# One stage for all eight samples, with the prompt's output projection streamed between its steps

## The edit

The two calls of `sample_attention` become one stage for all eight samples. Scores and windows exist twice (`s_sel`, `s_win`, `s_cmp`); the second half's scores lie in ring slot 2 (`scores1`). The K pages of all samples (`k0` to `k3`) are loaded one after the other into the four slots, ahead of anything else. The scores of both halves are made first, through two PSUM banks, and ACT copies them to SBUF; the penalty is then one DVE instruction in SBUF for each half.

`w_out` leaves the ring: it is loaded by SP into parts of the arena that held keys and queries, after `turned_tokens_read`, and into z where the mLSTM's values and the keys were. A new class `PromptOutput` holds the prompt's part of the output projection as 68 steps (4 steps of four transposes, 64 steps of one K tile's product) on banks 5 to 7; `OUT_PLAN` says how many steps stand at each named place between the samples' instructions. ACT and DVE take the results at the same places. `output_projection` keeps the samples' tile alone, and the mix stage goes. The copies of the window buffers go from ahead of `win0` to ahead of `w1_4` in the second half. The buffer of the memory input (`memx`) moves to another part of the arena.

```diff
 ORDER = ["in4", "qk0", "qk1", "in0", "in3", "in2", "in1", "cmpw", "cmp0", "cmp1", "cst"] + [f"cmp{b}" for b in range(2, DB)]
-for _g in range(2):
-    ORDER += [f"k{2 * _g}", f"k{2 * _g + 1}"] * (_g == 0) + [f"win{_g}", f"v{2 * _g}", f"v{2 * _g + 1}"]
-    ORDER += ["k2", "k3"] * (_g == 0)
-ORDER += ["w_out0", "w_out1", "wkv", "wqo", "mc0", "mc1"] + [f"w1_{i}" for i in range(8)] + [f"w2_{i}" for i in range(8)]
+ORDER += ["k0", "k1", "k2", "k3", "w_out", "scores1", "win0", "v0", "v1", "win1", "v2", "v3"]
+ORDER += ["wkv", "wqo", "mc0", "mc1"] + [f"w1_{i}" for i in range(8)] + [f"w2_{i}" for i in range(8)]
...
+for _n, _at in (("win1", 0), ("v2", 1), ("v3", 3)):
+    SLOT[_n] = _at
+for _i, _n in enumerate(ORDER[ORDER.index("wkv"):]):
+    SLOT[_n] = (2, 0, 1, 3)[_i % 4]
...
-GATHERED = [f"cmp{b}" for b in range(1, DB, 2)] + [n for g in range(2) for n in (f"k{2 * g}", f"v{2 * g}", f"v{2 * g + 1}")]
+GATHERED = [f"cmp{b}" for b in range(1, DB, 2)] + ["k0", "k2", "v0", "v1", "v2", "v3"]
...
+                if n == "w_out":
+                    sp.wait_ge(turned_free, 1)
+                    sp.wait_ge(ctp_st, 16)
+                    sp.wait_ge(kv_st, 16 * KV_STORES)
+                    for c in range(2):
+                        at, w = CH_AT[f"w_out{c}"]
+                        src = din["wst"][bass.ds(l, 1), at:at + P * w].rearrange("a (p w) -> (a p) w", p=P)
+                        if c == 0:
+                            sp.dma_start(ropf[:, 0:w], src).then_inc(w_out_ld[0], 16)
+                            continue
+                        src = src.rearrange("p (k n) -> p k n", k=KT)
+                        sp.dma_start(z[:, 0:4, ZV:ZV + 512], src[:, 0:4]).then_inc(w_out_ld[1], 16)
+                        sp.dma_start(z[:, 0:4, ZK:ZK + 512], src[:, 4:8]).then_inc(w_out_ld[1], 16)
+                    continue
+                if n == "w1_4":
...
+        def w_out(c, k):
+            return ropf[:, 512 * k:512 * k + 512] if c == 0 else z[:, k % 4, (ZV, ZK)[k // 4]:(ZV, ZK)[k // 4] + 512]
+        class PromptOutput:
+            BANKS = (5, 6, 7)
+            ITEMS = [("mix", 0), ("mix", 1), (0, 0), ("mix", 2), (0, 1), ("mix", 3), (0, 2), (0, 3)] + [(1, t) for t in range(TP)]
+            def __init__(self, plan):
+                self.tp, self.mixed, self.prod, self.added = [sem(f"pout_{n}") for n in ("turned", "copied", "products", "added")]
+                self.steps = [(i, q) for i, (c, _) in enumerate(self.ITEMS) for q in range(1 if c == "mix" else KT)]
+                self.upto, n = {}, 0
+                for label, steps in plan:
+                    n = min(n + steps, len(self.steps))
+                    self.upto[label] = n
+                self.at = {"pe": 0, "act": 0, "dve": 0}
+            def order(self, i):
+                kind = self.ITEMS[i][0] == "mix"
+                return sum((c == "mix") == kind for c, _ in self.ITEMS[:i + 1])
+            def done_with(self, pe, i):
+                pe.wait_ge(self.mixed if self.ITEMS[i][0] == "mix" else self.added, self.order(i))
+            def step(self, pe, i, q):
+                c, t = self.ITEMS[i]
+                bank = ps[:, self.BANKS[i % 3], :]
+                if q == 0 and i >= 3:
+                    self.done_with(pe, i - 3)
+                if c == "mix":
+                    for k in range(4):
+                        ins = nc.tensor.transpose(bank[:, k * P:k * P + P], z[:, t, ZO + P * k:ZO + P * k + P], ident)
+                    ins.then_inc(self.tp, 1)
+                    return
+                if q == 0:
+                    pe.wait_ge(w_out_ld[c], 16 * (c + 1))
+                if q == 4 and c == 0:
+                    pe.wait_ge(self.mixed, t + 1)
+                rows = z[:, t, ZQ + P * q:ZQ + P * q + P] if q < 4 else mixT[:, q - 4, t * P:t * P + P]
+                ins = nc.tensor.matmul(bank, rows, w_out(c, q), start=(q == 0), stop=(q == KT - 1))
+                if q == KT - 1:
+                    ins.then_inc(self.prod, 1)
+            def pe(self, pe, label):
+                while self.at["pe"] < self.upto[label]:
+                    self.step(pe, *self.steps[self.at["pe"]])
+                    self.at["pe"] += 1
+            def ended(self, i, label):
+                return i < len(self.ITEMS) and max(n for n, (j, _) in enumerate(self.steps) if j == i) < self.upto[label]
+            def act(self, act, label):
+                while self.ended(self.at["act"], label):
+                    i = self.at["act"]
+                    if self.ITEMS[i][0] == "mix":
+                        t = self.ITEMS[i][1]
+                        act.wait_ge(self.tp, t + 1)
+                        nc.scalar.copy(mixT[:, :, t * P:t * P + P],
+                                       ps[:, self.BANKS[i % 3], :].rearrange("p (k t) -> p k t", k=4)).then_inc(self.mixed, 1)
+                    self.at["act"] += 1
+            def dve(self, dve, label):
+                while self.ended(self.at["dve"], label):
+                    i = self.at["dve"]
+                    c, t = self.ITEMS[i]
+                    if c != "mix":
+                        dve.wait_ge(self.prod, self.order(i))
+                        half = x[:, t, 512 * c:512 * c + 512]
+                        nc.vector.tensor_tensor(half, ps[:, self.BANKS[i % 3], :], half, ALU.add).then_inc(self.added, 1)
+                    self.at["dve"] += 1
+        OUT_PLAN = [("scored", 2)]
+        for hb in range(2):
+            OUT_PLAN += [(("before", hb), 5), (("best", hb), 6), (("biased", hb), 6), (("short", hb), 4), (("turned", hb), 3),
+                         (("values", hb), 2), (("rows", hb), 4)]
+        OUT_PLAN += [("end", 8)] + [(("last", n), 8) for n in range(8)]
...
+        s_sel = [qkf[:, 0:PAST + NS], ring[:, SLOT["scores1"], 0:PAST + NS]]
+        s_win = [qkf[:, 2080:2080 + WIN + NS], qkf[:, 3784:3784 + WIN + NS]]
...
+                for hb in range(2):
+                    for i in range(2):
+                        arrived(pe, f"k{2 * hb + i}")
+                    for c in range(4):
+                        n = 4 * hb + c
+                        if n >= 2:
+                            pe.wait_ge(rc, n - 1)
+                        for b4 in range(4):
+                            at = 2048 * (b4 % 2) + 512 * c
+                            ins = nc.tensor.matmul(ps[rows[b4], SCORE[n % 2], :], qblk[:, 4 * hb + b4, :],
+                                                   slot(f"k{2 * hb + b4 // 2}")[:, at:at + 512], start=True, stop=True)
+                        ins.then_inc(ss, 1)
+                out.pe(pe, "scored")
+                for hb in range(2):
+                    wl = slot(f"win{hb}")
+                    out.pe(pe, ("before", hb))
+                    pe.wait_ge(pc_ok, hb + 1)
+                    nc.tensor.matmul(ps[:, SHORT, IMP_AT], cs("grp"), s_cmp[hb][:, 0:NC_S], start=True,
+                                     stop=True).then_inc(im, 1)
+                    pe.wait_ge(rc, 7 + hb)
+                    arrived(pe, f"win{hb}")
                     for b4 in range(4):
-                        at = 2048 * (b4 % 2) + 512 * c
-                        ins = nc.tensor.matmul(ps[32 * b4:32 * b4 + 32, 2 + c, :], qblk[:, 4 * hb + b4, :],
-                                               slot(kl[b4 // 2])[:, at:at + 512], start=True, stop=True)
-                    ins.then_inc(ss, 1)
-                arrived(pe, wl)
-                for b4 in range(4):
-                    ins = nc.tensor.matmul(ps[32 * b4:32 * b4 + 32, 1, :], qblk[:, 4 * hb + b4, :],
-                                           slot(wl)[:, 512 * b4:512 * b4 + 512], start=True, stop=True)
-                ins.then_inc(sw, 1)
-                pe.wait_ge(pc_ok, 1)
-                pe.wait_ge(cp, 1)
-                nc.tensor.matmul(ps[:, 0, 256:256 + NC_S], cs("grp"), s_cmp[:, 0:NC_S], start=True,
-                                 stop=True).then_inc(im, 1)
-                for i, (src, n) in enumerate(tiles):
-                    if i == 1:
-                        pe.wait_ge(ex, 2)
-                    if i == 6:
-                        pe.wait_ge(ex, 3)
-                    if i % 4 == 0:
+                        ins = nc.tensor.matmul(ps[rows[b4], SCORE[hb], :], qblk[:, 4 * hb + b4, :],
+                                               wl[:, 512 * b4:512 * b4 + 512], start=True, stop=True)
+                    ins.then_inc(sw, 1)
+                    out.pe(pe, ("best", hb))
...
+                    by_block = s_sel[hb][:, 0:PAST].rearrange("p (j s i) -> p j s i", j=16, s=32)
+                    bias = rep[:, 0:32].rearrange("p (o s i) -> p o s i", o=1, i=1).to_broadcast([P, 16, 32, 4])
+                    link(nc.vector.tensor_tensor(by_block, by_block, bias, ALU.add))
+                    nc.vector.tensor_reduce(st(hb, 8), s_sel[hb], AX.X, ALU.max, negate=True).then_inc(ms, 1)
+                    out.dve(dve, ("best", hb))
+                    out.dve(dve, ("biased", hb))
...
```

(44 more changed lines are left out.)

332 lines of the change are left out of this document (171 added, 161 removed).

## The program it belongs to

```
xp, xs: prompt and samples, normed and multiplied by one w_in
a = NSA attention: 8 query heads, 2 kv heads of 64; three parts, gated:
      compressed keys, the 8 best blocks of 64 past tokens, a window of 512
b = mLSTM (4 heads of 128)
x = x + concat(a, b) @ w_out            # MIX_W = 1024 rows, 1024 columns
x = x + cross_attn(rms_norm(x), memory)
x = x + square(relu(rms_norm(x) @ w1)) @ w2
```

```
imp   = sum over the group's heads of the compressed probabilities, by block
top   = the 8 best of 32 (+1) blocks, the first and the current forced
p_s   = softmax(q . k over the chosen blocks);  o_s = p_s @ v
```

## Where the time went without the edit

| | us |
|---|---|
| median of 3 runs | 2735.3 (2727.46 to 2738.63) |
| the profiled execution, its own time | 2730.66 |
| span of the profile | 2728.7 |
| PE busy | 2394.2 (88%) |
| PEld busy | 1518.9 (56%) |
| DVE busy | 863.3 (32%) |
| ACT busy | 488.9 (18%) |

### Its profile

One profiled execution on the slowest core, in us unless ns is written; L12 is line 12 of the kernel. 1 busy time (PEld: TensorE's weight loads), 2 busy tenths in 40 slices (PEclk: granted clock), 3 DMA queues, 4 the chain that ended last, 5 costly groups with the idle time before them and its releaser, 6 DMA issues. The chain is left out here.

```text
span 2728.7 us, 32037 instructions
## 1 busy us (share of the span) xinstructions
PE 2394.2 (88%) x11130; PEld 1518.9 (56%) x11130; DVE 863.3 (32%) x2282; ACT 488.9 (18%) x1178; POOL 153.7 (6%) x277
## 2 busy tenths in 40 slices
PE   6999999936867999999979999999378679999997
PEld 5646776523343888644456467765243448885443
DVE  2544436822144111000035444368132541110000
ACT  2202323600013111000032032245000321110000
POOL 0000122020000000000000001220200000000000
PEclk9999997966977999999989999979578779999999
DMA  5122244136111121120032133351341121122100
GB/s 201 64 69 97 85 126 148 40 92 232 62 55 61 69 86 62 75 92 31 0 144 76 64 99 99 106 168 33 122 187 62 54 93 62 62 93 75 62 31 39
DMA packets 79373, 237.27 MB, mean 87 GB/s; under 512 B 13690, under 2 KB 55995, under 8 KB 68483
## 3 DMA queue, kind: packets, MB, share of 16 engines
q1 hardware_dynamic: 60258, 180.08, 18.4%
q0 software_dynamic: 12544, 41.96, 4.9%
q10 hardware_dynamic: 6432, 13.36, 1.4%
HBM read 223.29 MB, written 20.40 MB: 89 GB/s over the span
## 5 line engine op out<-in xcount | busy, mean ns | idle before, releaser
L333 PE MATMUL ps<-hT,ring 128*128 128x272 f32 x2560 | 589.8, 393 | 0.9 <-DVE hT L492 0.9
L333 PEld LDWEIGHTS ps<-hT,ring 128*128 128x128 f32 x2560 | 486.5, 190 | 102.1 <-ACT hT L445 1.4
L2021 PE MATMUL ps<-ring,arena 128*128 128x512 f32 (+1 forms) x1280 | 472.4, 595 | 2.2 <-DVEq L234 2.2
L333 PE MATMUL ps<-ring,hT 128*128 128x512 f32 (+6 forms) x1408 | 398.4, 493 | 0.0
L2021 PEld LDWEIGHTS ps<-ring,arena 128*128 128x128 f32 (+1 forms) x1280 | 199.9, 174 | 273.7 <-issue 273.7
L333 PEld LDWEIGHTS ps<-ring,hT 128*128 128x128 f32 (+1 forms) x1408 | 194.8, 166 | 194.2 <-issue 184.0
L677 PE MATMUL ps<-ring 128*128 128x256 f32 x1024 | 253.0, 389 | 0.5 <-issue 0.5
L546 DVE TENSOR_TENSOR x<-ps,x 128x512 f32<-128x512 f32 x48 | 33.2, 692 | 575.2 <-PE ps L2021 451.3
L677 PEld LDWEIGHTS ps<-ring 128*128 128x128 f32 x1024 | 187.1, 192 | 48.1 <-issue 25.3
L1985 DVE TENSOR_SCALAR arena<-ps 128x272 f32<-128x272 f32 x64 | 28.3, 442 | 405.9 <-PE ps L333 405.9
L260 POOL DMA_DIRECT2D ring<-in_cx x128 | 69.2, 540 | 1481.1 <-issue 1481.1
(11 more groups left out here) (346 smaller groups left out, 2042.4 us busy)
## 6 DMA issues: line engine op xcount, KB each, us to landing
ring<-in_wst SPq DMA_DIRECT2D x54, 2048.0 KB, 8.6
ring<-in_cx SPq DMA_DIRECT2D x128, 128.0 KB
ring<-in_cx POOLq DMA_DIRECT2D x128, 128.0 KB, 2.3
ring<-in_kx POOLq DMA_DIRECT2D x128, 64.0 KB, 2.1
ring<-in_kx SPq DMA_DIRECT2D x128, 64.0 KB, 1.8
ring<-in_mkv SPq DMA_DIRECT2D x4, 2048.0 KB, 7.6
out_win_s<-in_win SPq DMA_DIRECT2D x16, 508.0 KB, 10.0
ring<-in_cT SPq DMA_DIRECT2D x2, 2048.0 KB, 7.7
```

Of the source, the lines that this page charges most:

```text
L333: ins = nc.tensor.matmul(bank[rows, 0:n], a, b, start=(m < groups), stop=(m >= len(mms) - groups))
L2021: ins = nc.tensor.matmul(ps[g * NS:g * NS + w, bank(half, t), :], hf[:, 8 * c + f, t * P:t * P + w], wt[:, f, :], start=(c == 0 and f < gr ...
```

## Forecast, written ahead of the run

PE was taken to idle in the samples' stages, waiting for late K pages and DVE/ACT chains, while the output projection had independent work. 132.4 us per layer saved 131.8 in all: 2603.5 us, 8-in-10 range 2578 to 2645.

## Measured

Faster: a run takes 4.8% less time than it did.

The changed kernel takes 2600.2 us (median of 4 runs, 2598.3 to 2605.1), the kernel before beside it 2731.4 (2725.8 to 2738.6): a ratio of 0.952, interval 0.949 to 0.955. The profiled execution has a span of 2598.8 us where it was 2728.7, and PE's share of busy time went from 88% to 91%, at a mean granted clock of 0.94 where it was 0.915.

A forecast was written before the change was run, and what follows sets the result against it.

The forecast's parts named there:

- step 5: PE's wait for the first window cache, landing at 567: 5.7 us, plus 2 of low clock; together 7.7, bounds 0 and 16.
- rival c: K2's page issue on GpSimd is slowed beside att2's DVE work: 42 us back per layer, 2688 us; chance 0.06.
- Steps 1, 2 and 8: In the samples' stage: time to the first product 3.2 us; short scores of both halves 2.2; last add, drain and meeting 1.0.
- Step 3: The 32 score products of both halves, ACT copying each bank and keeping up: 10.1 us, bounds 7 and 14.
- Step 4: The stream on PE: 64 one-K-tile steps at 0.858 us, 54.9, and 4 steps of four transposes, 2.5.
- Step 6: The samples' own PE work between the stream's steps: 16.4 us per half, 32.8 for both.
- Step 7: DVE and ACT work between window scores and exponentials, about 9 us, covered by 11 or 12 stream steps, under 2 to spare.
- Sum: Per layer: stage 114.4 us, merge 6.2, samples' turn 2.05, output stage 9.7; 132.4 for 200.1 and 196.5 before.
- my test: Wrong if the stage lasts over 130 us in either layer, or a stage outside grows by more than 3 us.
- (a): Loads behind w_out later, or ACT pacing scores: 8.3 + 4 us per layer, 2628 us; upper part of the forecast's 0.74.
- (b): The stream covers less; PE still waits at each chain of the samples, only page and window waits go: 2648 us; chance 0.10.
- (d): Stream and 32-column products in turns keep PE at the lower clock, making the kernel slower: 2803 us; chance 0.03.

The follow-up runs named there:

- second execution: The changed kernel itself, unaltered, measured and profiled again as the measure for its neighbours: 2596.2 us, 0.9506 of the kernel before.
- (1): Against the changed kernel, w_out's second half is loaded behind the first window cache instead of ahead of it: 2590.6 us, 0.9505 of the kernel before.
- (3): Changed kernel with w_out's second half behind the first window cache, and GpSimd issuing V0 only when that cache has landed: 2587.0 us, 0.947 of the kernel before.
- thin cover: Against the changed kernel, four stream steps instead of twelve between window scores and transposes in each half, the eight behind everything: 2602.5 us, 0.954.

## Review

### Why the prediction came true, step by step

The time was forecast at 2603 us and is 2600, and the mechanism is the one forecast: no wait for pages, the stream over the chains, one wait for the window. That the stage's length came out within 0.3 us is luck in part: 3.7 us too little in step 5 and 0.9 in step 2 stand against 2.0 and 2.4 too much in steps 3 and 6 and 1.0 of step 8 that lies outside.

- *Loads.* K2 and K3 came as forecast, in 49.9 us and by 506, no wait. The doubt about GpSimd beside att2 (rival c) fell: its K2 takes the same time beside att2 as beside idle engines. The rule that the Trainium skill states in "SBUF — State Buffer", section "SBUF: two separate sides" (VectorE in a two-port mode keeps GpSimd from writing descriptors), did not bite in this pair of runs; whether any instruction of att2 runs in such a mode the traces don't tell.
- *Steps 1, 2 and 8.* 3.29 us for 3.2; 3.1 for 2.2, at the lower clock (1.9 in the second execution, at the full one). Step 8's drain and meeting, 0.92 us, stand behind 651.1, where PE's last product ends, and so not in the 114.2 us.
- *Step 3.* 8.1 us for 10.1 (543.34 to 551.45). ScalarE's copies never hold PE by more than 0.5 us.
- *Step 4.* 64 steps of 0.858 hold wherever the clock is full: 3.43 us from one group of eight records to the next (572.48 to 575.91).
- *Step 5, the term that was mis-sized.* 8.48 us of wait, in the second execution 9.91, for 5.7, and 2.9 of low clock for 2.0 (window scores 1.94 for 1.06, the twelve steps behind them, from 567.40 to 579.34, 11.94 for some 9.9). The landing was right within 1.5 us (565.5 for 567), but by luck: the first issue came at 548.09 and not 551.5, and the landing took 17.4 us from there (18.9 in the second execution) and not 15.5. PE was earlier, at 557.0 and not 561.3: steps 2 and 3 by 1.1, att2's end by 3.2. I had priced the landing by delay after issue; what sets it, by edits (1) and (3), is 6 MB and V0 through full DMA engines.
- *Step 6.* The samples' own instructions, added up between the stream's, are 15.2 us in each half, 30.4 for 32.8.
- *Step 7, wrong in its margin.* "Under 2 us to spare" counted only the steps ahead of the first transposes. The long exponential is first needed by the seventh transpose, behind four more steps: it ends at 575.94 (the end of the first row below), that transpose stands at 583.01; in half 1 it ends at 619.36 for 624.42. So 7.1 and 5.1 us, and the thin cover shows the same.

```profile
575.75 0.19 ACT L1836 ACTIVATION_READ_ACCUMULATOR arena<-arena,stat 128x1 f32 x1
...
619.17 0.19 ACT L1836 ACTIVATION_READ_ACCUMULATOR ring<-ring,stat 128x1 f32 x1
```
- *Sum.* Stage 114.2 us for 114.4 (114.6 in layer 1); from there to the first square 22.0 us, for 6.2 + 2.05 + 9.7 and the 4.4 of hand-over that were there before. Layer 0 saves 68.2 us for 67.7, layer 1 64.6 for 64.1.
- *Outside.* Not at rest: my test said wrong if another stage grew by more than 3 us, and att2 took 3.3 us more in layer 1 (98.5 for 95.3), and 3.2 less in layer 0 (95.2 for 98.5). Its work is the same; the granted clock rose sooner or later. The windows of att2 in layer 0, before and after:

```profile
460.00:480.00 20.00, 20.00 (x88) 9.78 (x86) 15.85 (x57) 10.09 (x40) 1.97 (x2) 0.50 0.89 322
480.00:500.00 20.00, 20.00 (x118) 10.77 (x115) 16.89 (x55) 11.96 (x38) 0.00 (x0) 0.84 0.35 105
```
```profile
460.00:480.00 20.00, 20.00 (x97) 9.75 (x94) 16.51 (x60) 10.59 (x42) 6.51 (x12) 0.60 0.29 86
480.00:500.00 20.00, 20.00 (x133) 11.35 (x134) 19.01 (x62) 13.94 (x45) 6.90 (x12) 1.00 0.30 85
```
  The layers cancel. That it is chance and not the page issues beside it the other traces show: with K2 and K3 issued beside att2 it lasts between 94.8 and 98.7 us (eight traces, two layers each), without them, in the two runs with pages late, 98.4 three times and 95.2. The test was too tight for that. The second half of layer 0 is 2.7 us longer (from the first square, 635.2 for 632.4). From that square to the last product of the prompt's compression in layer 1 it is 1055.8 us before, 1058.7 in this execution, 1064.7 in the second of the same kernel, and 1052.5 to 1058.5 in the variants, so a few us there are chance as well.
- *Rivals.* Of (a), ScalarE does not pace the scores, and the window's wait is 2.8 to 4.2 us longer than forecast, of the 8.3 that it allowed. (b) is nearest to the run with the stream behind everything: forecast 2648, measured 2661, since in layer 0 the second window, and in both layers the clock, came on top. (d) fell: from 567 to 651 PE is busy 81.8 of 84 us at 0.97.

```profile
567.00:651.00 84.00, 81.80 (x560) 46.08 (x556) 28.79 (x62) 10.83 (x18) 3.74 (x4) 0.97 0.53 197
```
The stream goes round three banks and its products keep full rate here. So there is no sign of the clock that goes up and down in the Trainium skill, "TensorE: Matmul & The Clock Gate", section "A second HAM failure mode: psum-queue depth-cycling"; nor are there its short pauses between groups, since PE idles only 2.2 of the 84 us.

### What to carry to other kernels

Work that depends on nothing else, put into a stage that waits, is worth what the stage's waits sum to, plus what the gaps cost in clock: here 26.5 and 21.3 us of waits in the two layers, and some 10 of clock in each. Count the cover up to the instruction that needs the result, not to the first of its group. Before a load goes in ahead of one that is waited for, add the bytes of all queues that will run beside it: here the full DMA engines set the landing, not the issue.

### What the runs showed of the hardware

With 4 MB of w_out ahead of the window's loads on SyncE, window issues of 0.36 to 0.40 us took up to 5.95 us while 364 to 389 GB/s moved. With 2 MB ahead, in the runs (1) and (3), all eight took 0.35 to 0.41. GpSimd's issues of V0 took 0.99 and 0.98 us in the changed kernel and in (1). Full engines alone don't explain it, since in the changed kernel's first execution four window issues took 0.36 to 0.40 us at a DMA share of 1.03; what does is open.

Behind the wait for pages the granted clock was 0.67 without the stream, with PE busy 31 of 53 us, and 0.97 with it, busy 80 of 83.

Runs of one kernel differ by 10 us and more (2590.6 to 2604.0; 2573.5 to 2589.5), and in the traces an unchanged stage, att2, by up to 3.9 us (94.8 to 98.7) with where the clock rises. A wait differs too, the window's by 1.4 us between two executions (8.48 and 9.91). So one profiled execution doesn't tell a kernel's gain to 5 us.
